# Hybrid decoder layer on eight cores: the opening and four late conditioning steps in another order

### What does this kernel compute?

```python
mod = jax.nn.silu(c) @ ada_w + ada_b          # 9 vectors of 1024
(sh1, sc1, g1, sh2, sc2, g2, sh3, sc3, g3) = jnp.split(mod, N_MOD, axis=-1)
h = modulate(rmsnorm(x, norm1_g), sh1, sc1)   # norm(x) * (1 + sc1) + sh1
x = x + 0.5 * g1[:, None, :] * swiglu(h, ffn1_w_gate, ffn1_w_up, ffn1_w_down)
h = modulate(rmsnorm(x, norm2_g), sh2, sc2)
x = x + g2[:, None, :] * hybrid_mixer(h, w_in, forget_bias, conv_w, group_norm_g, w_out)
h = modulate(rmsnorm(x, norm3_g), sh3, sc3)
x = x + 0.5 * g3[:, None, :] * swiglu(h, ffn2_w_gate, ffn2_w_up, ffn2_w_down)
return rmsnorm(x, final_g)

def swiglu(h, w_gate, w_up, w_down):          # inner width 2816 = 22 chunks of 128
    return (jax.nn.silu(h @ w_gate) * (h @ w_up)) @ w_down
```

### What does the change do?

The half vectors of the scale are computed ahead of those of the shift, and the columns of ada_w are packed on the host in that order. VectorE puts the bias step of a half vector behind the eight rows of the next half, and TensorE does two partition sums ahead of block 0's statistics. Block 0's first two normalised tiles are made ahead of the last eight rows. Block 1's x comes in two halves that are issued when row 31 is done; GpSimd issues the second pair of first-layer weights when the first half has landed, and SyncE issues the last four `ada_early` loads when that second pair has landed. Block 0 takes its first four chunks in a row before block 1 starts. The four half vectors of rows 48 to 79 are summed on TensorE after chunks 52, 54, 57 and 59 of the order, where it was 50, 53, 56 and 59.

```diff
--- before.py
+++ after.py
@@ -22,6 +22,8 @@
 REST = 70
 NORM_MORE = (11, 5)
 N_CONST = 19
+MOD_ORDER = (1, 0, 2, 3, 4, 5, 6, 7, 8)
+MOD_AT = {6: 52, 7: 54, 8: 57, 9: 59}
 
 IN_UNITS = [(0, 256), (256, 256), (512, 256), (768, 256), (1024, 256), (1280, 264),
             (1544, 256), (1800, 256), (2056, 256), (2312, 256), (2568, 256), (2824, 256)]
@@ -216,6 +218,7 @@
         d_adg = [sem(f"d_adg{k}") for k in range(NROW)]
         d_xc = [sem(f"d_xc{k}") for k in range(8)]
         d_x = [sem(f"d_x{k}") for k in range(2)]
+        d_xh = [sem(f"d_xh{k}") for k in range(2)]
         d_x1s = [sem(f"d_x1s{k}") for k in range(2)]
         d_x1l = [sem(f"d_x1l{k}") for k in range(2)]
         d_hms = [sem(f"d_hms{k}") for k in range(8)]
@@ -273,7 +276,8 @@
             return order
 
 
-        ORDER = [(b, fc) for p in range(NFC // 2) for b in range(2) for fc in (2 * p, 2 * p + 1)]
+        TURNS = [(0, 0), (0, 1), (1, 0), (1, 1)] + [(b, p) for p in range(2, NFC // 2) for b in range(2)]
+        ORDER = [(b, fc) for b, p in TURNS for fc in (2 * p, 2 * p + 1)]
         ORDER += [(i, fc) for i in range(2, NB) for fc in range(NFC)]
         fpos = {key: q for q, key in enumerate(ORDER)}
 
@@ -291,15 +295,17 @@
                 return range(80 + 64 * (q - 66) // 88, 80 + 64 * (q - 65) // 88)
             return range(0)
 
-        HALF_AT = {q + 2: k // 8 for q in range(176) for k in rows_at(q) if k % 8 == 7}
+        HALF_AT = {MOD_AT.get(k // 8, q + 2): k // 8 for q in range(176) for k in rows_at(q) if k % 8 == 7}
 
         def act_tile(i, j):
             return act_of[1 if i == 1 else 0][j]
 
         def d_x_of(i, dc):
+            if i == 1:
+                return d_xh[dc // 4], 16
             if i in (2, 3):
                 return d_xc[dc], 16 * i
-            return d_x[i % 2], 16 * max(1, i // 2)
+            return d_x[i % 2], 16 * (i // 2 if i % 2 == 0 and i > 0 else 1 if i == 0 else i // 2 - 1)
 
         NORMS = norms_in_order()
 
@@ -381,13 +387,12 @@
                 close_group(mm, ("d1", i, h, dc))
 
             def ffn1_pair():
-                for p in range(NFC // 2):
-                    for b in range(2):
-                        gate_up(b, 2 * p)
-                        if p == 0 and b == 0:
-                            norm_stats("n1", 1)
-                        gate_up(b, 2 * p + 1)
-                    if p == 5:
+                for b, p in TURNS:
+                    gate_up(b, 2 * p)
+                    gate_up(b, 2 * p + 1)
+                    if p == 0 and b == 0:
+                        norm_stats("n1", 1)
+                    if p == 5 and b == 1:
                         for dc in range(8):
                             down(0, 0, dc)
                             down(1, 0, dc)
@@ -636,9 +641,11 @@
                     out_part(i, dc, (0, 4, 1, 5, 2, 6, 3, 7))
 
             pe.wait_ge(p_const, N_CONST)
+            mod_half(0)
+            mod_half(1)
             norm_stats("n1", 0)
-            for n in range(4):
-                mod_half(n)
+            mod_half(2)
+            mod_half(3)
             ffn1_pair()
             for i in range(2, NB):
                 ffn1(i)
@@ -709,6 +716,8 @@
                 if i > 1:
                     act.wait_ge(pe_done, G.end[("u1", 0 if i == 2 else i - 1, NFC - 1)])
                 hx = hT1 if i == 1 else hT
+                if i == 0:
+                    act.wait_ge(v_modc, 4)
                 for dc in range(8):
                     act.wait_ge(v_nm1, 8 * i + dc + 1)
                     c0 = dc if i < NB else 24 + dc
@@ -739,15 +748,17 @@
                 e.activation(sl[q % 3][:], ps[:], AF.Silu).then_inc(a_silu, 1)
 
             def ffn1_pair():
-                for p in range(NFC // 2):
-                    for b in range(2):
-                        silu(b, 2 * p)
-                        if p == 0 and b == 0:
-                            for dc in range(8):
-                                square("n1", 1, dc)
-                            rstd("n1", 1)
-                            h1(1)
-                        silu(b, 2 * p + 1)
+                for b, p in TURNS:
+                    silu(b, 2 * p)
+                    if p == 0 and b == 0:
+                        for dc in range(4):
+                            square("n1", 1, dc)
+                    silu(b, 2 * p + 1)
+                    if p == 0 and b == 0:
+                        for dc in range(4, 8):
+                            square("n1", 1, dc)
+                        rstd("n1", 1)
+                        h1(1)
                 for dc in range(8):
                     square("n1", 2, dc)
                 rstd("n1", 2)
@@ -951,12 +962,13 @@
             def mod_half(n):
                 v, hc = n // 2, n % 2
                 ps = group(("mod", v, hc))
+                v = MOD_ORDER[v]
                 c0 = v * 8 + 4 * hc
                 e.tensor_tensor(modc[:, c0:c0 + 4], ps[:, 0:4], adabc[:, c0:c0 + 4], ALU.add).then_inc(v_modc, 1)
                 if hc == 0:
                     return
                 dve.wait_ge(v_modc, n + 1)
-                if v == 1:
+                if n == 1:
                     mod_derive(0)
                 elif v == 2:
                     mod_gate(0)
@@ -1020,17 +1032,16 @@
                                        ALU.mult, ALU.add).then_inc(v_dn1, 1)
 
             def ffn1_pair():
-                for p in range(NFC // 2):
-                    for b in range(2):
-                        if p == 6:
-                            dve.wait_ge(pe_done, G.end[("d1", b, 0, 7)])
-                        gated(b, 2 * p)
-                        if p == 0 and b == 0:
-                            nt_free("n1", 0)
-                            for dc in range(8):
-                                nm("n1", 1, dc)
-                        gated(b, 2 * p + 1)
-                    if p == 5:
+                for b, p in TURNS:
+                    if p == 6:
+                        dve.wait_ge(pe_done, G.end[("d1", b, 0, 7)])
+                    gated(b, 2 * p)
+                    gated(b, 2 * p + 1)
+                    if p == 0 and b == 0:
+                        nt_free("n1", 0)
+                        for dc in range(8):
+                            nm("n1", 1, dc)
+                    if p == 5 and b == 1:
                         dve.wait_ge(v_mods, 2)
                         for dc in range(8):
                             down(0, 0, dc)
@@ -1234,14 +1245,18 @@
             dve.wait_ge(d_adab, 16)
             dve.wait_ge(a_scol, 1)
             dve.wait_ge(p_const, N_CONST)
-            for v in range(2):
-                for hc in range(2):
-                    for kc in range(8):
-                        ada_row(16 * v + 8 * hc + kc)
-                    mod_half(2 * v + hc)
-            dve.wait_ge(v_mods, 1)
-            dve.wait_ge(d_x[0], 16)
-            for dc in range(8):
+            for n in range(4):
+                for kc in range(8):
+                    ada_row(8 * n + kc)
+                if n > 0:
+                    mod_half(n - 1)
+                if n == 2:
+                    dve.wait_ge(v_mods, 1)
+                    dve.wait_ge(d_x[0], 16)
+                    nm("n1", 0, 0)
+                    nm("n1", 0, 1)
+            mod_half(3)
+            for dc in range(2, 8):
                 nm("n1", 0, dc)
             ffn1_pair()
             for i in range(2, NB):
@@ -1342,7 +1357,11 @@
             load_x(0)
             for c in range(2, 8):
                 load_ada(c)
-            load_x(1)
+            sp.wait_ge(v_ada, 32)
+            for k in range(2):
+                e.dma_start(out=xb[1][:, 4 * k:4 * k + 4, :].rearrange("p a t -> p (a t)"),
+                            in_=x_d[1][:, 4 * k * TB:(4 * k + 4) * TB]).then_inc(d_xh[k], 16)
+            sp.wait_ge(d_w1[1], 32)
             for c in range(8, 12):
                 load_ada(c)
             keep_d1(0)
@@ -1459,6 +1478,8 @@
 
             gp.wait_ge(v_ada, 20)
             for u in range(22):
+                if u == 2:
+                    gp.wait_ge(d_xh[0], 16)
                 if u == 10:
                     gp.wait_ge(v_ada, 32)
                 if u == 14:
@@ -1601,7 +1622,7 @@
         win[u, :, 0:8 * ncol] = _units(f32(w_in), c0, ncol)
     shared = {
         "adae": np.ascontiguousarray(f32(ada_w)[:, 0:3072].reshape(2, 4, 128, 3, 2, 512).transpose(3, 4, 0, 2, 1, 5)
-                                     .reshape(12, 128, 2048)),
+                                     [list(MOD_ORDER[0:3])].reshape(12, 128, 2048)),
         "ada": np.ascontiguousarray(f32(ada_w)[:, 3072:].reshape(8, 128, 6, 2, 512).transpose(2, 3, 0, 1, 4)),
         "adabc": _col(ada_b), "vecs": vecs,
         "w1g": _ffn_resident(f32(ffn1_w_gate)), "w1u": _ffn_resident(f32(ffn1_w_up)), "w1d": _down(f32(ffn1_w_down)),
```

### What did one profiled run look like?

One profiled execution on the slowest core, in us unless ns is written; L12 is line 12 of the kernel. 1 busy time (PEld: TensorE's weight loads), 2 busy tenths in 40 slices (PEclk: granted clock), 3 DMA queues, 4 the chain that ended last, 5 costly groups with the idle time before them and its releaser, 6 DMA issues.

```text
span 3046.9 us, 42953 instructions; the slowest of 8 cores (3026.6 to 3046.9 us)
## 1 busy us (share of the span) xinstructions
PE 2891.6 (95%) x13840; PEld 1247.9 (41%) x13840; DVE 1126.5 (37%) x1832; ACT 1489.1 (49%) x2483; POOL 180.6 (6%) x322
## 2 busy tenths in 40 slices
PE   3999899999999979999999999999999999999997
PEld 1444344444444434444443343343334333433343
DVE  4322443433343344354353343243225222521343
ACT  3202242423423454545546646656774776588631
POOL 1010211111110000000000000000000000000000
PEclk9999999999999979999999999999999999999999
DMA  9483969768666434354363353345226222612253
GB/s 268 79 147 89 217 151 200 154 147 203 138 158 164 117 113 149 116 169 146 107 190 118 103 182 115 93 120 167 82 71 193 89 77 66 199 56 70 85 180 117
DMA packets 109318, 411.45 MB, mean 135 GB/s; under 512 B 14192, under 2 KB 14192, under 8 KB 102384
## 3 DMA queue, kind: packets, MB, share of 16 engines
q1 hardware_dynamic: 85968, 294.37, 31.8%
q0 software_dynamic: 23136, 114.33, 17.5%
HBM read 404.99 MB, written 72.37 MB: 157 GB/s over the span
## 4 chain that ended last, share of the span: by engine, by line
PE 84%; DMA 5%; ACT 4%; issue 3%; DVE 2%; POOL 0%; SPq 0%; DVEq 0%; ACTq 0%; POOLq 0%
PE pb L512 19%; PE pb L360 16%; PE pb L524 10%; PE pb L380 8%; PE pb L574 8%; PE pb L434 5%; PE pb L495 5%; PE pb L622 4%; PE pb L467 3%; PE pb L455 2%; PE pb L348 2%; DMA wsl<-sin 2%; DMA xb<-xc 1%; ACT pt L797 1%; PE pb L440 1%
## 5 line engine op out<-in xcount | busy, mean ns | idle before, releaser
L797 ACT ACTIVATE pt<-pb,biasT 128x512 bf16<-128x512 f32 (+3 forms) x1152 | 685.8, 650 | 337.7 <-PE pb L434 227.4
L512 PE MATMUL pb<-hF,wsl 128*128 128x512 bf16 x2816 | 733.3, 383 | 24.2 <-DVE sg L1166 19.9
L512 PEld LDWEIGHTS pb<-hF,wsl 128*128 128x128 bf16 x2816 | 261.6, 98 | 352.9 <-issue 88.1
L739 ACT ACTIVATE sl<-pb 128x512 bf16<-128x512 f32 x176 | 104.5, 594 | 536.6 <-PE pb L360 536.4
L360 PE MATMUL pb<-hT,W1g 128*128 128x512 bf16 x1408 | 339.8, 383 | 9.5 <-DMA W1u<-w1u 5.0
L574 PE MATMUL pb<-pt,Vc 128*128 128x512 bf16 (+3 forms) x1152 | 331.3, 367 | 18.3 <-DVE osb L1192 13.9
L524 PE MATMUL pb<-actT,wsl 128*128 128x512 bf16 x1408 | 343.5, 380 | 3.0 <-DVE xb L1181 3.0
L360 PE MATMUL pb<-hT,W1u 128*128 128x512 bf16 x1408 | 334.4, 380 | 0.0
L1166 DVE SCALAR_TENSOR_TENSOR sg<-th,pb 128x512 bf16<-128x512 f32 x176 | 120.9, 687 | 521.7 <-ACT th L856 455.2
L380 PE MATMUL pb<-actT,wd 128*128 128x512 bf16 x1192 | 261.5, 379 | 2.9 <-DVE actT L1008 2.9
L1008 DVE TENSOR_TENSOR actT<-pb,sl 128x512 bf16<-128x512 f32 x154 | 106.4, 691 | 354.8 <-PE pb L360 290.7
(11 more groups left out here) (135 smaller groups left out, 2298.1 us busy)
## 6 DMA issues: line engine op xcount, KB each, us to landing
wsl<-sin SPq DMA_DIRECT2D x88, 512.0 KB, 5.2
wsl<-s2g SPq DMA_DIRECT2D x88, 512.0 KB, 3.8
wsl<-s2u SPq DMA_DIRECT2D x88, 512.0 KB, 3.7
ada_late<-ada POOLq DMA_DIRECT2D x96, 256.0 KB, 7.2
wsl<-s2d SPq DMA_DIRECT2D x64, 384.0 KB, 3.1
wsl<-s2d SPq DMA_DIRECT2D x64, 320.0 KB, 2.9
wd<-s1d SPq DMA_DIRECT2D x48, 384.0 KB, 23.2
wsl<-sout SPq DMA_DIRECT2D x32, 512.0 KB, 4.3
```

What stands on the lines that cost most here:

```text
L512: mm = e.matmul(ps[:], wv[:, kc, (fc % 2) * 128:(fc % 2 + 1) * 128], hF[:, kc, :], start=(kc == 0), stop=(kc == 7))
L797: e.activation(pt[(2 * s + half) % 6][:, n0:TB], ps[:, n0:TB], AF.Exp, bias=biasT[:, kb, h:h + 1], scale=0.125).then_inc(a_p, 1)
```

### How fast was the old version?

| | |
|---|---|
| time, median of 3 runs | 3039.53 us (3037.34 to 3058.48) |
| the profiled execution's own time | 3048.39 us |
| its span, slowest core (spans of the eight cores) | 3046.9 us (3026.6 to 3046.9) |
| TensorE matmul busy | 2891.6 us, 95% of the span |
| ScalarE busy | 1489.1 us, 49% |
| VectorE busy | 1126.5 us, 37% |
| chain that ended last | PE 84%, DMA 5%, ACT 4%, issue 3%, DVE 2% |
| granted TensorE clock, mean of each core | 0.981 to 0.989 |

### Faster or slower?

Faster: a run takes 0.6% less time than it did.

The changed kernel took 3034.96 us, the kernel before 3054.44 us (medians of 20 runs each). The ratio of the undisturbed runs is 0.994, with a 95% interval of 0.9913 to 0.9966: a gain of 0.6%, or 18 us of 3039.5 us (10 to 26 us by the interval). Both medians hold executions in which the cores of one die had a lower granted clock (up to 3549.58 us); the ratio leaves them out.

A forecast was written before the change was run, and what follows sets the result against it. It took TensorE as the limit in most of the kernel, with the change acting where TensorE idles; 10 + 7 us in the opening plus 4 us from late half vectors made 21 us, giving 3019 us, range 3008 to 3031.

The forecast's parts named there:

- The earlier start: Opening: with VectorE's rows and the DMA reordered, the first chunk starts near 47 us, 10 us earlier.
- Four chunks in a row: Opening: block 1's normalisation hides behind two of block 0's four chunks; five chunks done near 71 us, 7 us gained.
- The late half vectors: TensorE's waits of 6.46 and 4.14 us: summing two and one chunks later gains 4 of the 10.6 us.
- The sum: Whole kernel: 17 us in the opening and 4 us later make 21 us, which the rest passes on.
- The slower outcome it named: Block 1's x, second weights and last four conditioning loads chain, landing 25 us later than counted: about 3045 us.

### Why was the prediction right in its direction and wrong in its number?

The main cause of the measured 0.6% is TensorE's work in the opening, which came 13.3 us earlier: block 0's first down group began at 142.2 us instead of 155.5 us (medians of the eight cores, which reach from 141.5 to 142.7 and from 155.0 to 157.8). Two of its parts carry it. With block 1 taking its turn after two chunks again, and its statistics between the first two, the group began 7.6 us later; with VectorE's bias steps, block 0's first two normalised tiles and its statistics in their old order, 5.4 us later. 7.6 and 5.4 make 13.0 of the 13.3. With block 1's x and the last four early loads back behind the first eight, it began no later (142.1 us); with the late half vectors summed at their old places, 0.5 us later, within the scatter of the cores.

The step that put the measured time outside the range around 3019 us was the level it was counted from; behind it, all three gains came out smaller than counted.

**The level it was counted from.** The prediction took 3039.53 us, the middle of three runs, as the time before, and subtracted 21 us to reach 3019. In the 20 runs that the result rests on, the kernel before had its median at 3054.44 us. Of the 16 us between 3019 and the measured 3034.96 us, which lay above the range of 3008 to 3031, this step is 15: three runs that reach from 3037.34 to 3058.48 us don't fix a level to within 10 us, and the range had no term for it. The forecast amounts to a ratio of 3019 / 3039.53 = 0.993, and 0.994 was measured (0.9913 to 0.9966). That they come so close is luck in part, since the traces show 13.3 of the 21 us counted.

**The earlier start, counted at 10 us: 8.8 us.** The 10 us were counted on one core, and on that core the start moved 9.7 us; the median core's moved 8.8. That VectorE's 9.71 us wait behind block 0's statistics, and the later gap at each half vector, set the start was right. With the old order of VectorE and TensorE put back alone the first chunk began at 54.1 us, 6.0 us later. The rest of the 8.8 us came from the weights no longer waiting behind x and rows, and it was worth nothing further on: with the DMA order put back the first chunk began 3.0 us later and the down groups at the same time. The step took an earlier start for a gain of the same size. It is one only where the group then runs at full pace; here it is fed a tile every 0.83 us by VectorE and ScalarE, and what ends it is the last tile, not its start.

The Trainium skill, DMA: Bandwidth & Descriptors, section "Queues, rings and completion order", says that each DMA engine goes round-robin between the queue rows that have work. The times fit that: with x and rows queued ahead on SyncE's queue the first weights, issued on GpSimd's from 33.05 us on, had landed by 51.4 us on core 2, while the last of those rows landed at 76.1 us; in the changed kernel the weights, issued at the same time, had landed by 44.2 us there. No row here shows the turns of the packets themselves.

**Four chunks in a row, counted at 7 us: 4.5 us as what is left of the 13.3 beyond the start, 7.6 us when it alone is undone.** The mechanism was right: block 1's statistics, norm and eight tiles now run behind two chunks of TensorE's work, and its first gate group waits in pieces of 0.3 to 0.6 us instead of being fed tile by tile through six microseconds. The parts are not worth the sum of 10 and 7. The count had five chunks done at 71 us; it was 75 us. Five chunks at the 3.4 us it gives and a start at 47 us would end at 64 us, so its 71 holds 7 us that it doesn't itemise. The first chunk took 9.1 us from its first matmul (median of the cores), not 3.4: the tiles feed its gate group for 6.3 us, and its up group then took 2.7 to 3.6 us instead of 1.89. That second part is the clock. In the changed kernel's profiled execution matmuls of 512 columns ran 0.43 us apart on all eight cores until 56 to 59 us, the lower of the clock's two levels (1.2 GHz), and 0.22 us apart after it, the upper one (2.4 GHz).

Part of what was gained is the clock too. The kernel before was granted 0.85 of it in 70 to 80 us on core 1, right behind the stretch in which it was fed tile by tile, the changed kernel 1.00. The up group at the end of that stretch took 3.2 us before (median of the cores; 2.61 us on core 1) and 1.89 us after, so of the 13.3 us some 1.3 are the clock's. The prediction read the end of that group on core 1 as 80.8 us; it was 81.5. The Trainium skill, TensorE: Matmul & The Clock Gate, section "Part 1: The HAM clock gate", puts the gate's fall to half rate down to idleness of the engine; these windows agree, as does the kernel with turns of two, which had 0.71 there.

**The late half vectors, counted at 4 us: nothing.** The prediction had named the right cause, rows on a busy DMA, and still counted 4 of the 10.6 us. What the trace shows in its place: on core 1 TensorE waited 6.7 us on the half vectors and 3.5 us on the gated products, 10.2 us against 10.6; over the cores both together have a median of 9.0 us against 9.4. VectorE sits in the queue before a row that has not landed, and TensorE, let past the half vector, runs into the products that VectorE has not made. The stretch from block 2's first gate group to the end of its first eight down groups took 78.8 us before, 79.5 us after, and 77.4 us with the places put back alone; that kernel had a ratio of 0.9933 (0.9889 to 0.9976) to the kernel before, so the places are not what made the kernel faster.

**The sum.** 13 us in the opening is shown; 18 us of 3039.5 is measured, with an interval that reaches down to 10 us. That the rest of the kernel passes the 13 us on is borne out by the spans of undisturbed cores: with the DMA order put back their median was 3020.2 us, with the late places put back 3018.4 us, against 3033.4 us in the kernel before, so 13 to 15 us. With the half vectors' old order it was 3029.4 us and with turns of two 3031.5 us. These two lose more by the end than at the down groups (9 to 13 us, where it was 5.4 and 7.6), and why is not shown; each rests on eight cores, and the cores of one kernel lie up to 24 us apart. One place of scatter is known: from the down groups that close blocks 0 and 1 to block 2's first gate group, where TensorE waits for squares of a tile of x that has just come from memory, the undisturbed cores of the six kernels took from 36.2 to 43.2 us.

**The slower outcome it named,** a chain of x, second weights and last rows that lands 25 us late, did not come: the second weights cost TensorE at most 1.4 us (core 0), and no wait for rows held TensorE between 80 and 142 us.

### What carries over to other kernels?

When a stage is fed piece by piece by another engine, price a change by when the last piece comes and not by when the first work starts; a start that moved 3.0 us was worth nothing here, and an order that let the feeding run behind other work was worth 7.6 us. Moving a consumer later does not help while its producer waits on the DMA in the same in-order queue as other products: on one core the 10.6 us of waits came back as 6.7 and 3.5. Predict a change as a ratio, and take the level from more runs than three where the runs of one kernel differ by 20 us.

### What did the runs show of the hardware?

The granted clock of a window can read 1.00 where TensorE runs at half of it. In the changed kernel's profiled execution six of the eight cores have no clock record before 56.2 to 57.3 us, and the windows ahead of it read 1.00; yet block 0's statistics took as long on them as at half rate. Core 0 as a timeline, and one of its windows:

```profile
31.44 3.57 PE L354 MATMUL pb<-sq,mean_b 128*128 128x512 bf16 x8
```

```profile
50.00:56.00 6.00, 4.45 (x10) 1.10 (x10) 3.08 (x5) 4.61 (x7) 2.34 (x5) 1.00 0.84 253
```

At the full rate such a group takes 1.89 us. So the clock of an opening is read from the time of its matmuls.

Cores that do the same work can differ in the clock. Cores 1 and 5 of that execution rose to the full clock at 34 to 35 us, about when those statistics ended (their next eight small matmuls took 1.02 us, against 1.84 on the other six), and fell back to 0.50 at 37 to 38 us, for 20.5 us. They reached the full rate for good at 57.7 and 58.5 us, 0.4 to 2.3 us after the others, and their down groups began at 142.2 and 142.7 us, within the range of the others (141.5 to 142.7 us).

Cores 4 and 5 of the same execution were granted 0.81 for 151 to 155 us, cores 6 and 7 of their die 1.00 for most of that time; eight matmuls took 2.27 us instead of 1.89, and the two ended 7 to 30 us behind the other six.
